# Experts packed in 22 units instead of 24

### Which function is being tuned?

```python
glog = hf @ w_rg + b_rg
gprob = softmax(glog); gsel = argmax(glog); pg = gprob[gsel]
elog = (hf @ w_re + b_re).reshape(T, 4, 8)[gsel]
topv, topi = top_k(softmax(elog), 2)
expert_idx = gsel * 8 + topi;  wts = pg * topv / sum(topv)
...
def run_block(xi, e):            # w_g, w_u: 1024 x 512, w_d: 512 x 1024 per expert
    return (silu(xi @ w_g[e]) * (xi @ w_u[e])) @ w_d[e]
...
out[token] += yb * wts           # then x2 = x1 + out, a gated projection and a last norm
```

### What was edited?

Ranks 0 to 7 keep a unit each. Ranks 8 to 15 get 96 places, and ranks 16 to 19 get 64: two experts of 96 and one of 64 fill two units, 96 + 32 and 32 + 96, the 64 being split over both. Ranks 20 to 31 pair up as before. That is 8 + 8 + 6 = 22 units. A unit of the middle kind does each product in three slices of 64, 32 and 32 places. A tile of a shared expert is loaded once and kept until its second unit has used it. The order of the units is new, routing works out the first place of a rank by a sum of steps, and the overflow loop has 24 blocks in groups of six.

```diff
@@ -1832,33 +1836,85 @@
 
 
 
-NSINGLE = 16
-NPAIRED = (NE - NSINGLE) // 2
-NUNIT = NSINGLE + NPAIRED
-GROUP = 5
-NOVER = 20
+NFULL, NTRIO, NPAIRED = 8, 4, 6
+TRIO_RANK, SHARED_RANK, PAIR_RANK = NFULL, NFULL + 2 * NTRIO, NFULL + 3 * NTRIO
+TRIO_BLOCK, PAIR_BLOCK = NFULL, NFULL + 2 * NTRIO
+NUNIT = NFULL + 2 * NTRIO + NPAIRED
+GROUP = 6
+NOVER = 24
 SLOTS = (NUNIT + NOVER) * P
 HALF = P // 2
-UNITS = []
 PINNED = 3
-for _i in range(NPAIRED):
-    UNITS += [(_r, (_r,)) for _r in (range(PINNED) if _i == 0 else range(2 * _i + 1, min(2 * _i + 3, NSINGLE)))]
-    UNITS += [(NSINGLE + _i, (NSINGLE + _i, NSINGLE + NPAIRED + _i))]
+RANK_STEPS = ((0, -TRIO_RANK * P), (TRIO_RANK + NTRIO, 5 * SW - 2 * NTRIO * P),
+              (SHARED_RANK, -2 * SW - 2 * NTRIO * P), (PAIR_RANK, -3 * SW), (PAIR_RANK + NPAIRED, HALF - NPAIRED * P))
+
+
+def first_slot(r):
+
+    return P * r + P * min(max(r, TRIO_RANK), PAIR_RANK) + sum(c for at, c in RANK_STEPS if r >= at)
+
+
+def room(r):
+
+    return P - SW * (r >= TRIO_RANK) - SW * (r >= SHARED_RANK)
+
+
+def units_of():
+
+    cells = {}
+    for r in range(NE):
+        for at in range(first_slot(r), first_slot(r) + room(r), SW):
+            assert at not in cells
+            cells[at] = r
+    assert sorted(cells) == list(range(0, NUNIT * P, SW))
+
+    def unit(b):
+        parts, at = [], 0
+        while at < P:
+            r = cells[b * P + at]
+            n = SW
+            while at % (2 * n) == 0 and at + 2 * n <= P and all(cells[b * P + x] == r for x in range(at, at + 2 * n, SW)):
+                n *= 2
+            parts.append((r, slice(at, at + n)))
+            at += n
+        return b, tuple(parts)
+
+    full, trio, pair = iter(range(PINNED, NFULL)), iter(range(TRIO_BLOCK, PAIR_BLOCK, 2)), iter(range(PAIR_BLOCK, NUNIT))
+    units = [unit(b) for b in range(PINNED)]
+    for kind in "PPFTTPTFPTFPFFP":
+        if kind == "T":
+            b = next(trio)
+            units += [unit(b), unit(b + 1)]
+        else:
+            units.append(unit(next(full if kind == "F" else pair)))
+    return units
+
+
+UNITS = units_of()
+assert len(UNITS) == NUNIT
+
+
+def ranks_of(u):
+
+    return sorted({r for r, _ in UNITS[u][1]}, key=lambda r: [q for q, _ in UNITS[u][1]].index(r))
 
 
 LATE_AT = T_AT - 7 * WBLK
 RING_HOMES = (HT_AT, HT_AT + WBLK) + tuple(LATE_AT + _j * WBLK for _j in (4, 5, 6, 0, 1, 2, 3))
 RING = len(RING_HOMES)
 EARLY_SLOTS = 5
-NAUX = 9 + PINNED
-STREAM, LOAD = [], {}
+NAUX = 9 + PINNED + 2 * len(RANK_STEPS)
+STREAM, LOAD, LAST_USE = [], {}, []
 for _u in range(NUNIT + 1):
     for _kind, _v in ((("gate", _u), ("down", _u - 1), ("up", _u)) if _u != NUNIT - 1 else
                       (("gate", _u), ("up", _u), ("down", _u - 1))):
         if 0 <= _v < NUNIT:
-            for _r in UNITS[_v][1]:
-                LOAD[_kind, _v, _r] = len(STREAM)
-                STREAM.append((_kind, _v, _r))
+            for _r in ranks_of(_v):
+                if (_kind, _r) not in LOAD:
+                    LOAD[_kind, _r] = len(STREAM)
+                    STREAM.append((_kind, _r))
+                    LAST_USE.append(_v)
+                LAST_USE[LOAD[_kind, _r]] = _v
 NLOAD = len(STREAM)
 FIXED = RING - 1
 LAST_HOME0 = NLOAD - 1 - (NLOAD - 1) % RING
@@ -1879,7 +1935,7 @@
         return view(c, ring_at(i), KF, D) if STREAM[i][0] == "down" else view(c, ring_at(i), KD, FF)
 
     def load(eng, i):
-        kind, _, r = STREAM[i]
+        kind, r = STREAM[i]
         w, n = src[kind]
         e = r if i < FIXED else eng.value_load(c.perm_i[0:1, r:r + 1], min_val=0, max_val=NE - 1)
         eng.dma_start(tile(i), w[bass.ds(e * n, n), :].rearrange("(p k) n -> p k n", p=P)
@@ -1903,11 +1959,12 @@
         return v
 
     iota, bonus, step_no, SEL = take(NE), take(NE), take(NOVER), take(STRIPS, P)
+    rank_steps = take(2, len(RANK_STEPS))
     assert at[0] <= W_AT
     at[0] = T_AT + 3300
     lane, block_at, tok, strip_no, step8 = take(P), take(NUNIT + NOVER), take(NT), take(1), take(NEG)
     assert at[0] <= T_END
-    return iota, bonus, step_no, SEL, lane, block_at, tok, strip_no, step8
+    return iota, bonus, step_no, SEL, rank_steps, lane, block_at, tok, strip_no, step8
 
 
 def stage_route(nc, c):
@@ -1927,8 +1984,9 @@
     ES, E2, eq8, one8, tmp8 = [take(NT, NEG) for _ in range(5)]
     OH = take(2, NT, NE)
     OHS, POS, TMP, FAR = [take(NT, NE) for _ in range(4)]
-    iota, bonus, step_no, SEL, lane, block_at, tok, strip_no, step8 = route_tables(c)
+    iota, bonus, step_no, SEL, rank_steps, lane, block_at, tok, strip_no, step8 = route_tables(c)
     cnt, key, rank, shift, first, excess, jump = [take(NE) for _ in range(7)]
+    stepped = take(NE, len(RANK_STEPS))
     extra, cum, over = take(NE), take(NE), take(NOVER + 1)
     more = take(NE, NEG)
     GT = take(NE, NE)
@@ -1969,7 +2027,7 @@
     c.w_tok = view(c, T_AT, 2, NT)
     c.slot_i = view(c, T_AT + 20, 2, NT).bitcast(I32)
     c.idx = view(c, T_AT + 40, NB)
-    c.over_i = view(c, T_AT + 84, NOVER + 1).bitcast(I32)
+    c.over_i = view(c, T_AT + 88, NOVER + 1).bitcast(I32)
     step = c.sem("route_step")
     ge, ve, rank_mm, pos_mm = c.sem("g_exp"), c.sem("v_exp"), c.sem("rank_mm"), c.sem("pos_mm")
     gd_done, vd_done, oh_done, lane_done, idx_mm = (c.sem("gd_done"), c.sem("vd_done"), c.sem("oh_done"),
@@ -2170,9 +2228,16 @@
         do(v.tensor_reduce(rank, GT, AX.X, ALU.add))
 
 
-        do(v.tensor_scalar(shift, rank, float(NSINGLE + NPAIRED), -float(P * NPAIRED - HALF), ALU.is_ge, ALU.mult))
-        do(v.scalar_tensor_tensor(out=first, in0=rank, scalar=float(P), in1=shift, op0=ALU.mult, op1=ALU.add))
-        do(v.tensor_scalar(shift, rank, float(NSINGLE), -float(HALF), ALU.is_ge, ALU.mult))
+        over_ranks = rank_steps.unsqueeze(2).to_broadcast([P, 2, NE, len(RANK_STEPS)])
+        tt(stepped, bcast(rank, len(RANK_STEPS)), over_ranks[:, 0], ALU.is_ge)
+        tt(stepped, stepped, over_ranks[:, 1], ALU.mult)
+        do(v.tensor_reduce(jump, stepped, AX.X, ALU.add))
+        do(v.tensor_scalar(first, rank, float(TRIO_RANK), float(PAIR_RANK), ALU.max, ALU.min))
+        tt(first, first, rank, ALU.add)
+        do(v.scalar_tensor_tensor(out=first, in0=first, scalar=float(P), in1=jump, op0=ALU.mult, op1=ALU.add))
+        do(v.tensor_scalar(shift, rank, float(TRIO_RANK), None, ALU.is_ge))
+        do(v.scalar_tensor_tensor(out=shift, in0=rank, scalar=float(SHARED_RANK), in1=shift, op0=ALU.is_ge, op1=ALU.add))
+        do(v.tensor_scalar(shift, shift, -float(SW), None, ALU.mult))
 
 
         do(v.scalar_tensor_tensor(out=excess, in0=cnt, scalar=-float(P), in1=shift, op0=ALU.add, op1=ALU.subtract))
@@ -2259,8 +2324,7 @@
             c.route["sp"](sp)
 
             def slot_free(i):
-                kind, u, _ = STREAM[i - RING]
-                sp.wait_ge(used[kind], u + 1)
+                sp.wait_ge(used[STREAM[i - RING][0]], LAST_USE[i - RING] + 1)
 
             for i in range(RING, NLOAD):
                 slot_free(i)
@@ -2291,21 +2355,15 @@
             c.route["pe"](pe)
             mm = nc.tensor.matmul
 
-            def strips(u):
-
-                ranks = UNITS[u][1]
-                n = P // len(ranks)
-                return [(r, slice(j * n, j * n + n)) for j, r in enumerate(ranks)]
-
             def landed(kind, u):
-                for r in UNITS[u][1]:
-                    i = LOAD[kind, u, r]
+                for r in ranks_of(u):
+                    i = LOAD[kind, r]
                     pe.wait_ge(c.ring_in[i % RING], 16 * (i // RING + 1))
 
             def product(out, u, kind, ks):
                 for k in ks:
-                    for r, rows_ in strips(u):
-                        last = mm(out[rows_, :], XT[:, u % 2, k, rows_], c.ring_tile(LOAD[kind, u, r])[:, k, :],
+                    for r, rows_ in UNITS[u][1]:
+                        last = mm(out[rows_, :], XT[:, u % 2, k, rows_], c.ring_tile(LOAD[kind, r])[:, k, :],
                                   start=(k == 0), stop=(k == KD - 1))
                 return last
 
@@ -2335,8 +2393,8 @@
                 for half in range(2):
                     cols = slice(half * 512, half * 512 + 512)
                     for k in range(KF):
-                        for r, rows_ in strips(u):
-                            last = mm(y_ps[rows_, cols], ACT_T[:, u % 2, k, rows_], c.ring_tile(LOAD["down", u, r])[:, k, cols],
+                        for r, rows_ in UNITS[u][1]:
+                            last = mm(y_ps[rows_, cols], ACT_T[:, u % 2, k, rows_], c.ring_tile(LOAD["down", r])[:, k, cols],
                                       start=(k == 0), stop=(k == KF - 1))
                 last.then_inc(down_mm, 1)
```

More of the change, by code:

```diff
@@ L1060, in _ @@
                     keep_out(m - 2)
-BLANKS = 5
+BLANKS = 4
 CH = 4
@@ L1660, in _ @@
             g = nc.gpsimd
-            iota, bonus, step_no, SEL, lane, block_at, tok, strip_no, step8 = tables
+            iota, bonus, step_no, SEL, rank_steps, lane, block_at, tok, strip_no, step8 = tables
```

(4 more changed lines are left out.)

### What did one profiled run look like?

The page is one execution under the profiler, slowest core; times in us unless marked ns, Lnnn a source line. Parts: engine busy times, 40 slices in busy tenths (PEclk is TensorE's granted clock), DMA queues, the critical chain, the costliest instruction groups (busy, mean ns, idle before and its releaser), DMA issues. The chain is left out here.

```text
span 1856.7 us, 23215 instructions
## 1 busy us (share of the span) xinstructions
PE 1765.6 (95%) x8503; PEld 894.0 (48%) x8503; DVE 751.6 (40%) x1539; ACT 317.8 (17%) x552; POOL 271.6 (15%) x390
## 2 busy tenths in 40 slices
PE   7999999899999998979999998999999999998997
PEld 4564554556566664544455444443333333433443
DVE  4201104433334354555322226444444444443665
ACT  2000001222222233322110113200000000000122
POOL 1000004200000002332300000421111122100330
PEclk9999999999999999999999999899999999998999
DMA  8012110344344638999747425699999999998541
GB/s 288 6 19 87 49 52 1 107 139 162 117 162 142 219 100 293 355 378 330 261 170 284 162 82 229 224 344 424 423 425 424 425 423 424 421 429 320 199 153 62
DMA packets 137027, 432.38 MB, mean 233 GB/s; under 512 B 26581, under 2 KB 65194, under 8 KB 124626
## 3 DMA queue, kind: packets, MB, share of 16 engines
q1 hardware_dynamic: 101026, 337.16, 47.7%
q0 software_dynamic: 20288, 62.98, 9.4%
q10 hardware_dynamic: 15600, 30.75, 4.4%
HBM read 378.99 MB, written 55.51 MB: 234 GB/s over the span
## 5 line engine op out<-in xcount | busy, mean ns | idle before, releaser
L2308 PE MATMUL psum<-arena 128*128 128x512 f32 (+1 forms) x1024 | 337.1, 595 | 0.0
L915 PE MATMUL psum<-arena 128*128 128x384 f32 (+1 forms) x768 | 253.9, 476 | 4.2 <-ACT arena L946 4.1
L2410 DVE TENSOR_TENSOR arena<-arena,psum 32x128 f32<-32x128 f32 x384 | 143.4, 373 | 267.2 <-PE psum L2308 256.0
L2308 PEld LDWEIGHTS psum<-arena 128*128 128x128 f32 (+1 forms) x1024 | 131.6, 163 | 203.0 <-issue 203.0
L2339 PE MATMUL psum<-arena 128*64 128x512 f32 (+1 forms) x512 | 170.4, 596 | 10.0 <-issue 6.0
L915 PEld LDWEIGHTS psum<-arena 128*128 128x128 f32 x768 | 139.8, 191 | 77.8 <-issue 6.0
L1959 POOL DMA_INDIRECT arena<-moe_in,arena x96 | 98.5, 1026 | 385.3 <-DVE arena L2392 322.4
L2339 PEld LDWEIGHTS psum<-arena 128*64 128x64 f32 (+1 forms) x512 | 68.5, 163 | 111.9 <-issue 111.9
L1764 PE MATMUL psum<-arena 128*128 128x512 f32 x256 | 114.7, 604 | 1.6 <-PEq L1539 1.6
L2689 PE MATMUL psum<-arena 128*128 128x512 f32 x256 | 111.4, 592 | 1.4 <-DVE arena L2721 1.4
L330 PE MATMUL psum<-arena 128*128 128x512 f32 x256 | 111.8, 593 | 0.7 <-DMA arena<-in_w_in 0.7
(11 more groups left out here) (298 smaller groups left out, 1846.6 us busy)
## 6 DMA issues: line engine op xcount, KB each, us to landing
arena<-in_w_exp_gate SPq DMA_DIRECT2D x32, 2048.0 KB, 22.1
arena<-in_w_exp_up SPq DMA_DIRECT2D x32, 2048.0 KB, 18.9
arena<-in_w_exp_down SPq DMA_DIRECT2D x32, 2048.0 KB, 21.4
arena<-in_cache_v POOLq DMA_DIRECT2D x128, 256.0 KB, 9.4
arena<-in_cache_k SPq DMA_DIRECT2D x124, 256.0 KB, 8.6
arena<-in_w_in SPq DMA_DIRECT2D x24, 1024.0 KB, 6.2
moe_out<-arena ACTq DMA_DIRECT2D x24, 512.0 KB, 10.4
arena<-in_w_in SPq DMA_DIRECT2D x5, 2048.0 KB, 20.1
```

The source lines that it names most:

```text
L915: done = mm(c.bank[7][:, 0:b - a], WG[blk % 2][:, k, q * P:(q + 1) * P], HT[p // NCOL][:, k, :], start=(k == 0), stop=(k == KD - 1))
L2308: last = mm(out[rows_, :], XT[:, u % 2, k, rows_], c.ring_tile(LOAD[kind, u, r])[:, k, :], start=(k == 0), stop=(k == KD - 1))
L2410: v.tensor_tensor(ACT_T[SW * s:SW * s + SW, u % 2, :, SW * q:SW * q + SW], SG[r, cols].rearrange("p (d k) -> p k d", k=KF), up_ps[r, cols] ...
```

### How long did it take before?

| what | value |
| --- | --- |
| median of 3 runs | 1859.94 us |
| profiled execution, its own time | 1858.34 us |
| span in its trace | 1856.7 us |
| TensorE (PE) busy | 1765.6 us, 95% of the span |
| VectorE (DVE) busy | 751.6 us, 40% |
| gate and up matmuls (L2308) | 337.1 us in 1024, 0.0 us idle before |
| down matmuls, both forms (L2339) | 170.4 us in 512, 10.0 us idle before |
| expert tiles, gate, up, down: median from issue to landing | 22.1, 18.9 and 21.4 us |
| overflow blocks | none: no matmul of that loop is in the trace |

### Did it help?

Slower: a run takes 8.3% more time than it did.

The changed kernel takes 2009.13 us (median of 4 runs, 2008.05 to 2012.32) against 1858.03 us before: a ratio of 1.083, 95% interval 1.0807 to 1.0853. The forecast was 1852 us, 1842 to 1863. The profiled execution took 2012.32 us, its span is 2010.4 us.

A forecast was written before the change was run, and what follows sets the result against it. The prediction took the expert stage to turn from TensorE-bound to DMA-bound: 10 us gained of TensorE's 43, less about 2 us for routing and 1 us for the tail, sum -7, giving 1852 us, 8 times in 10 between 1842 and 1863.

The forecast's parts named there:

- if three slices (64, 32 and 32 places) also run side by side: Expert stage: condition under which two units fewer, at 21.4 us each, save TensorE 43 us.
- the sum: Whole kernel: 10 us gained in the expert stage, against about 2 us in routing and 1 us in the tail: -7.
- A slower trio unit would cost little: Expert stage: a slower unit of three slices costs little, since 30 us of TensorE's 43 us gain are idle anyway.
- The strongest way to the other side: Overflow loop: an expert of ranks 8 to 15 exceeds 96 tokens, six blocks run, about 2070 us; slower overall 0.15.
- The DMA limit: Expert stage: all 96 weight tiles still load, so DMA engines become the bound; 10 us of the 43 gained.
- Routing: Before the expert stage: some seven small added vector operations cost about 2 us.
- The tail: After the expert stage: its weights come closer behind the experts' weights, costing 1 us.

### Why was the prediction wrong?

**Main cause.** A unit with slices of 64, 32 and 32 places takes two turns of TensorE at every step of a product, one for the 64 and one for both of 32: eight units take 45.7 us each instead of 21.5, 8 x 24.2 = 194 us more, less 2 x 21.5 = 43 us for the two units that are gone: +151 us, which is by how much the expert stage grew (666.0 us after 515.2). With the mixed units cut into four slices of 32 places, all else alike, a mixed unit took 21.7 us and the kernel 1855.33 us. With the third slice left out, so that one of 64 and one of 32 places remained, a mixed unit still took 44.5 us and the kernel 2008.58 us. With the same three slices, but those of 64 run first in each product and those of 32 behind them, a mixed unit took 42.3 us and the kernel 1980.13 us: most of the time is the two turns, not the change of width.

The Trainium skill, page "TensorEngine Tiling (Array Packing)", section "Key Properties", lists that changing the tiling mode, not just the tile, drains TensorE. The traces agree in so far as slices of 64 and of 32 places, two such modes, took turns in every kernel that held both: the down products took 15.04 us with 64, 32 and 32 places, and 7.07 us with four slices of 32.

**The step that failed** is "if three slices (64, 32 and 32 places) also run side by side". It was drawn from two slices of 64, which do run side by side; the trace before also held slices of 32 columns that do (48 records start within 3.5 us, though each takes 0.49 us). Both have one width. No row showed different widths together. In place of one turn the trace after shows two, 45.7 us a mixed unit instead of 21.5, and the sum held no term for that.

**"A slower trio unit would cost little, as 30 us of TensorE's gain are idle anyway."** The allowance was about 30 us over eight units, under 4 us each; the excess was 24.2 us each. The allowance could take about a sixth of a unit, not a doubling.

**The strongest way to the other side** was named as an overflow block, near 2070 us. The time did end on that side, but not by that way: no matmul of the overflow loop is in the trace after.

**The DMA limit**, that the stage would turn from TensorE's to the DMA engines', was right as a mechanism, but it didn't apply to the kernel as changed: with mixed units at two turns, the DMA engines ran at 222 GB/s there and TensorE waited for no tile. In the kernel with slices of 32 it did apply. The DMA engines were full (406 to 425 GB/s), TensorE was idle for 31.7 us of 256, and 6.1 us of the 43 were left in the stage, where the sum had 10. The sum took the last tile to land near 1682 us, with 7.1 us of products behind it. In that kernel the last tile was issued 10.0 us earlier than before (1653.2, not 1663.2 us), but took 34.4 us to land, where 21.4 had been taken. So it landed at 1687.6 us, 5.6 us later than the sum had it (the stage itself began 3.6 us later), and the stage ended 8.5 us behind it, at 1696.1.

**Routing** was put at 2 us. The added vector operations take 1.75 us (the table of first places ends at 1150.12 instead of 1148.36 us), and the product that waits for them starts 1.84 us later (1160.53, not 1158.69). The stage begins 3.1 us later, as that product also took 7.06 us instead of 5.82. In both kernels the granted clock falls from 1.00 to 0.50 at about 1162 us, and the later product has more of its time behind that: its mean clock is 0.57, where it was 0.76. (It also goes over 46 columns instead of 44; that was not tried apart.) The tail was put at 1 us more; it took 0.2 us less in the changed kernel and 2.7 us more in the one with slices of 32. So even with the slices side by side the terms came to +3.6, -6.1 and +2.7 us, where the sum had +2, -10 and +1, and nothing was left of the gain.

What stays open: how much the tiles kept for a second unit add to the waits in the kernel with slices of 32. From 1536.3 to 1566.6 us SyncE issued no tile, and the rate fell to 406 GB/s in that stretch; no kernel tried that apart.

### What carries over to other kernels?

Before narrow matmuls are packed beside each other, look at their widths: two of 64 or four of 32 cost what one of 128 costs, but 64 beside 32 costs two turns. Cut every slice to the narrowest width of the group, even where one expert fills several slices; four slices of 32 took 7.07 us where 64 + 32 + 32 took 15.04. And where DMA engines are full in a stage that TensorE bounds, work taken from TensorE alone is worth only what the loads leave: here about 6 us of 43 in the stage, and nothing in the kernel's time (1855.33 us against 1855.79).

### What did the runs show of the hardware?

Changing the width has a cost beside the idle columns. The weight loads of the changed kernel inside a mixed unit, by the timeline (PEld):

```profile
1383.23 0.14 PEld L2366 LDWEIGHTS psum<-arena 128*32 128x32 f32 x4 [0.81 <-issue]
1384.21 0.19 PEld L2366 LDWEIGHTS psum<-arena 128*64 128x64 f32 x2 [0.84 <-issue]
1385.21 0.14 PEld L2366 LDWEIGHTS psum<-arena 128*32 128x32 f32 x4 [0.81 <-issue]
1386.19 0.19 PEld L2366 LDWEIGHTS psum<-arena 128*64 128x64 f32 x2 [0.84 <-issue]
```

The same in the kernel that runs one width after the other:

```profile
1383.26 0.14 PEld L2375 LDWEIGHTS psum<-arena 128*64 128x64 f32 x1 [0.29 <-issue]
1383.69 0.14 PEld L2375 LDWEIGHTS psum<-arena 128*64 128x64 f32 x1 [0.29 <-issue]
1384.12 0.14 PEld L2375 LDWEIGHTS psum<-arena 128*64 128x64 f32 x1 [0.29 <-issue]
```

A matmul shows as two records, so a turn of one width is two loads: 0.86 us where the width stays (1383.26 to 1384.12), 0.98 to 1.00 us where it changes after each turn. That is about 0.13 us a change. A mixed unit would change its width up to 48 times, 6 us, but it gained only 3.4 us over the sorted order. Part comes back where one product ends in the width with which the next begins, in the other columns: their last and first slices then share a turn. The loads of the changed kernel show it three times in a unit: between down and up, between up and gate (at 1390.16 us, four loads where the turns of 64 around it have two) and between gate and down (1405.08 us). An estimate from these figures: 48 turns of 0.99 us less three are 44.6 us, and the mixed unit from 1375.29 us took 44.7. The first two of these places:

```profile
1375.27 0.11 PEld L2397 LDWEIGHTS psum<-arena 128*32 128x32 f32 x2 [0.81 <-issue]
1375.29 0.11 PEld L2366 LDWEIGHTS psum<-arena 128*32 128x32 f32 x2
1375.30 0.12 PEld L2397 LDWEIGHTS psum<-arena 128*32 128x32 f32 x2
1375.32 0.12 PEld L2366 LDWEIGHTS psum<-arena 128*32 128x32 f32 x2
...
1390.16 0.20 PEld L2366 LDWEIGHTS psum<-arena 128*64 128x64 f32 x4 [0.84 <-issue]
```

Busy time shows none of this: TensorE counts as busy for all 45 us of a mixed stretch, at full clock, although by the two turns half of its columns stand still.
